# Feed-forward opening of a hybrid decoder step: x in halves, root table ahead, norm rows in pairs on two engines

### What is the reference?

```python
def rmsnorm(x, g):
    xf = x * lax.rsqrt(jnp.mean(x * x, axis=-1, keepdims=True) + EPS)
    return xf * g

def swiglu_ffn(x, g, w_gate, w_up, w_down):          # D_MODEL 1024, D_FF 2816
    h = rmsnorm(x, g)
    return (jax.nn.silu(h @ w_gate) * (h @ w_up)) @ w_down

x += 1/2 * swiglu_ffn(x, ffn1)                        # first feed-forward
x += token_mixer(rmsnorm(x))                          # RG-LRU and gated linear attention
x += cross_attend(rmsnorm(x), mem_k, mem_v)           # 256 memory tokens
x += 1/2 * swiglu_ffn(x, ffn2)                        # second feed-forward
y  = rmsnorm(x, final_norm)
```

### What was edited?

x of group 0 arrives in two transfers of four rows each, and the transfers of the constants and the gains move from SyncE's queue to ScalarE's. A small Sqrt on ScalarE, ahead of everything, loads that table. Five norms (group 0, 1 and 2 of the first feed-forward, 1 and 2 of the second) use `norm_pairs` in place of `norm_rows`: VectorE scales two rows, ScalarE rounds them (`pair_highs`), VectorE subtracts, and TensorE waits pair by pair. For three of these norms the second quad is squared into a second buffer. The column sums and the spread of groups 1 and 2 stand later in TensorE's order, behind weight products, and ScalarE's order in the first body is changed to match.

```diff
--- before.py
+++ after.py
@@ -87,6 +87,7 @@
 
 
 NORMS = {}
+PAIRED = [("ffn1", 0), ("ffn1", 1), ("ffn1", 2), ("ffn2", 1), ("ffn2", 2)]
 AFTER_XA = [("xan", 1), ("xan", 2), ("ffn2", 0)]
 
 
@@ -100,7 +101,7 @@
     elif kind == "fin":
         a = Norm(kind, n, 1, 8, NS[n], 1)
     else:
-        a = Norm(kind, n, 1, 8, NS[n], 2)
+        a = Norm(kind, n, 1, 8, NS[n], 4 if (kind, n) in PAIRED else 2)
     a.index = len(NORMS)
     before = list(NORMS.values())
     a.quads = a.groups * a.rows // 4
@@ -377,6 +378,8 @@
         tile_done, evicted = sem("tile_done"), sem("evicted")
 
         squared, summed, sq_used = sem("squared"), sem("summed"), sem("sq_used")
+        x_half_in, sqrt_ready = sem("x_half_in"), sem("sqrt_ready")
+        rows_out, hi_out = sem("rows_out"), sem("hi_out")
 
         scaled, normed = sem("scaled"), sem("normed")
 
@@ -463,9 +466,13 @@
             elif kind == "fin":
                 eng.wait_ge(x_added, 2 * DOWNS - 3 * KT + KT * (n + 1))
 
-        def squares(kind, q):
-
-            return sq_b if kind == "fin" and q else sq
+        def squares(kind, n, q):
+
+            return sq_b if q and (kind == "fin" or (kind, n) in (("ffn1", 0), ("ffn1", 1), ("ffn2", 1))) else sq
+
+        def pair_rows(n, i):
+
+            return frow[:, 2 * i % 4:2 * i % 4 + 2, TOK - NS[n]:TOK]
 
         def rows_apart(kind, n):
 
@@ -474,12 +481,15 @@
 
         @block.sync
         def _(sp):
+            def load_x_half(h, done):
+                sp.dma_start(x[:, 4 * h:4 * h + 4, tokens(0)], a["x"].rearrange("(k p) t -> p k t", p=P)[:, 4 * h:4 * h + 4, tokens(0)])\
+                  .then_inc(done, 16)
+
             def load_x(n):
                 sp.dma_start(x[:, :, tokens(n)], a["x"].rearrange("(k p) t -> p k t", p=P)[:, :, tokens(n)]).then_inc(x_in[n], 16)
 
-            load_x(0)
-            sp.dma_start(cst[:, :], a["consts"][:, 0:NC_A]).then_inc(const_in, 16)
-            sp.dma_start(vec[:, 0:NV], a["vectors"]).then_inc(const_in, 16)
+            load_x_half(0, x_in[0])
+            load_x_half(1, x_half_in)
 
             def ffn_load(f, it, k):
                 src = [a[f"ffn{f + 1}_{w}"] for w in ("gate", "up", "gate", "up", "down", "down")]
@@ -686,12 +696,17 @@
                         before = [k for k, v in NORMS.items() if v.index == p.index - 1]
                         if before and not rows_apart(*before[0]):
                             act.wait_ge(normed, p.out0)
+                    if kind == "ffn1" and n == 0 and q:
+                        act.wait_ge(x_half_in, 16)
                     if kind == "fin":
                         act.wait_ge(sq_used, p.sq0 + q - 1)
                         act.wait_ge(hid_done, 2 * GATE_UP_STEPS)
+                    elif kind == "ffn1" and p.sq0 + q < 5:
+                        if p.sq0 + q >= 2:
+                            act.wait_ge(sq_used, p.sq0 + q - 1)
                     elif p.sq0 + q:
                         act.wait_ge(sq_used, p.sq0 + q)
-                    nc.scalar.activation(squares(kind, q)[:, :, 0:p.N], norm_source(kind, n, q), ACT.Square).then_inc(squared, 1)
+                    nc.scalar.activation(squares(kind, n, q)[:, :, 0:p.N], norm_source(kind, n, q), ACT.Square).then_inc(squared, 1)
 
             def norm_root(kind, n):
                 p = NORMS[kind, n]
@@ -707,6 +722,15 @@
                 norm_squares(kind, n)
                 norm_root(kind, n)
 
+            def pair_highs(kind, n):
+
+                for i in range(4):
+                    if i < 3:
+                        act.wait_ge(rows_out, 3 * PAIRED.index((kind, n)) + i + 1)
+                    else:
+                        read_wait(act, "rb", kind, n, 0)
+                    nc.scalar.activation(a_hi[n][:, 2 * i:2 * i + 2, :], pair_rows(n, i), ACT.Copy).then_inc(hi_out, 1)
+
             def ffn(f):
                 kinds = (("ffn1", "mix"), ("ffn2", "fin"))[f]
 
@@ -723,22 +747,36 @@
                     if first:
 
                         if f == 0:
-                            norm("ffn1", 0)
+                            norm_squares("ffn1", 0)
+                            ffn_prep(0, 0, 0)
+                            ffn_prep(0, 0, 1)
+                            act.wait_ge(const_in, 32)
+                            norm_root("ffn1", 0)
                             norm_squares("ffn1", 1, (0,))
-                        for k in range(4):
-                            ffn_prep(f, 0, k)
-                            if k == (3 if f else 1):
-                                norm_squares(kinds[0], 1, (1,))
+                            pair_highs("ffn1", 0)
+                            norm_squares("ffn1", 1, (1,))
+                        else:
+                            ffn_prep(1, 0, 0)
+                            ffn_prep(1, 0, 1)
+                            norm_squares("ffn2", 1, (1,))
+                        ffn_prep(f, 0, 2)
+                        ffn_prep(f, 0, 3)
                         norm_root(kinds[0], 1)
-                    step(q0, 0, first)
-                    if first:
+                        step(q0, 0, first)
                         norm_squares(kinds[0], 2, (0,))
-                    for k in (4, 5):
-                        ffn_prep(f, it, k)
-                        if first and k == 5:
-                            norm_squares(kinds[0], 2, (1,))
-                            norm_root(kinds[0], 2)
-                        step(q0, k - 3, first)
+                        pair_highs(kinds[0], 1)
+                        step(q0, 1, first)
+                        norm_squares(kinds[0], 2, (1,))
+                        ffn_prep(f, it, 4)
+                        step(q0, 2, first)
+                        norm_root(kinds[0], 2)
+                        ffn_prep(f, it, 5)
+                        pair_highs(kinds[0], 2)
+                    else:
+                        step(q0, 0, first)
+                        for k in (4, 5):
+                            ffn_prep(f, it, k)
+                            step(q0, k - 3, first)
 
                     if f == 0 and not last:
                         for j in range(3):
@@ -766,7 +804,10 @@
                     body(it, False, False)
                 body(ITS - 1, False, True)
 
-            act.wait_ge(const_in, 32)
+            act.dma_start(cst[:, :], a["consts"][:, 0:NC_A]).then_inc(const_in, 16)
+            act.dma_start(vec[:, 0:NV], a["vectors"]).then_inc(const_in, 16)
+            act.wait_ge(sqrt_ready, 1)
+            nc.scalar.activation(st[:, 1, 0, 0:1], st[:, 0, 0, 0:1], ACT.Sqrt)
             ffn(0)
 
 
@@ -959,7 +1000,7 @@
 
                 p = NORMS[kind, n]
                 dve.wait_ge(squared, p.sq0 + q + 1)
-                buf = squares(kind, q)
+                buf = squares(kind, n, q)
                 link(nc.vector.tensor_tensor(buf[:, 0:2, 0:p.N], buf[:, 0:2, 0:p.N], buf[:, 2:4, 0:p.N], ALU.add))
                 nc.vector.tensor_tensor(buf[:, 0, 0:p.N], buf[:, 0, 0:p.N], buf[:, 1, 0:p.N], ALU.add).then_inc(summed, 1)
 
@@ -1022,6 +1063,33 @@
                     if between and half == 0:
                         between()
 
+            def norm_pairs(kind, n):
+
+                p = NORMS[kind, n]
+                done = 4 * PAIRED.index((kind, n))
+
+                def low(i):
+                    dve.wait_ge(hi_out, done + i + 1)
+                    nc.vector.tensor_tensor(a_lo[n][:, 2 * i:2 * i + 2, :], pair_rows(n, i), a_hi[n][:, 2 * i:2 * i + 2, :].bitcast(F32),
+                                            ALU.subtract).then_inc(normed, 1)
+
+                full_wait(dve, "rb", kind, n, 0)
+                for i in range(4):
+                    if i >= 2:
+                        dve.wait_ge(normed, p.out0 + i - 1)
+                    for r in range(2):
+                        c = GAINS[kind] + 2 * i + r
+                        ins = nc.vector.scalar_tensor_tensor(out=pair_rows(n, i)[:, r, :], in0=x[:, 2 * i + r, tokens(n)],
+                                                             scalar=vec[:, c:c + 1], in1=bank("rb", kind, n, 0)[:, 0:p.N],
+                                                             op0=ALU.mult, op1=ALU.mult)
+                    if i < 3:
+                        ins.then_inc(rows_out, 1)
+                    else:
+                        release(ins, "rb", kind, n, 0)
+                    if i:
+                        low(i - 1)
+                low(3)
+
             def norm_wait_free(kind, n):
 
                 if kind == "mix" and n == 0:
@@ -1052,17 +1120,18 @@
                     for s in range(6):
                         ft, n = ffn_step(first, s)
                         N = NS[n]
-                        if first and s == 0 and f == 0:
-                            norm_head("ffn1", 0)
-                            norm_sum("ffn1", 1, 0)
-                            norm_rows("ffn1", 0, lambda: norm_sum("ffn1", 1, 1))
-                            norm_head("ffn1", 1, ())
```

(38 more changed lines are left out.)

### Where does the old version spend its time?

How to read it: one execution, slowest core, us unless ns; L and a number is a source line. 1 busy time by engine, 2 the same in 40 slices (tenths; PEclk the granted TensorE clock), 3 DMA queues, 4 the chain that set the end, 5 groups by cost and what they waited for, 6 DMA issues and landing times.

```text
span 2539.8 us, 36650 instructions
## 1 busy us (share of the span) xinstructions
PE 2436.4 (96%) x15004; PEld 2363.6 (93%) x15004; DVE 1092.5 (43%) x1747; ACT 465.4 (18%) x647; POOL 467.8 (18%) x199
## 2 busy tenths in 40 slices
PE   4999999999999899999999999998999999999997
PEld 4999999999999889898888999778999999999996
DVE  5544444444443564453633423225444444444435
ACT  3222112212221231411310211212111111111111
POOL 2444344334440000000000000011112211221210
PEclk9999999999999999999999999999999999999998
DMA  4454544445542454555567366651111111011001
GB/s 148 152 205 153 194 182 179 155 170 198 193 162 83 151 183 149 198 201 214 215 224 277 133 215 232 216 183 40 43 50 45 38 50 50 33 50 50 33 34 70
DMA packets 88445, 352.37 MB, mean 139 GB/s; under 512 B 7840, under 2 KB 15408, under 8 KB 78128
## 3 DMA queue, kind: packets, MB, share of 16 engines
q1 hardware_dynamic: 88368, 351.24, 37.9%
HBM read 280.49 MB, written 70.72 MB: 138 GB/s over the span
## 4 chain that ended last, share of the span: by engine, by line
PE 92%; DVE 6%; ACT 1%; issue 1%; DMA 0%; DVEq 0%; ACTq 0%
PE ps L1483 27%; PE ps L1485 27%; PE ps L1484 27%; PE ps L1877 1%; PE ps L1830 1%; PE ps L1501 1%; PE ps L1617 1%; PE ps L1619 1%; PE ps L1618 1%; PE ps L1863 1%; PE ps L1514 1%; PE ps L1703 1%; DVE a_lo L1020 1%; DVE frow L988 1%; DVE sq L963 1%
## 5 line engine op out<-in xcount | busy, mean ns | idle before, releaser
L1483 PE MATMUL ps<-a_hi,w_sb 128*128 128x384 f32 (+1 forms) x2112 | 693.6, 328 | 21.0 <-DVE a_lo L1020 21.0
L1485 PE MATMUL ps<-a_hi,w_sb 128*128 128x384 f32 (+1 forms) x2112 | 691.7, 328 | 0.0
L1484 PE MATMUL ps<-a_lo,w_sb 128*128 128x384 f32 (+1 forms) x2112 | 691.7, 328 | 0.0
L618 POOL TENSOR_TENSOR w_sb<-w_raw,w_sb 128x1024 fp32r<-128x1024 f32 x132 | 319.2, 2427 | 1579.4 <-ACT w_sb L667 1579.4
L1483 PEld LDWEIGHTS ps<-a_hi,w_sb 128*128 128x128 f32 x2112 | 399.3, 189 | 22.7 <-DVE a_lo L1020 22.7
L1484 PEld LDWEIGHTS ps<-a_lo,w_sb 128*128 128x128 f32 x2112 | 399.3, 189 | 0.0
L1485 PEld LDWEIGHTS ps<-a_hi,w_sb 128*128 128x128 f32 x2112 | 399.1, 189 | 0.0
L1084 DVE SCALAR_TENSOR_TENSOR x<-ps,x 128x384 f32<-128x384 f32 (+1 forms) x528 | 279.1, 534 | 204.1 <-PE ps L1485 203.9
L1070 DVE TENSOR_TENSOR hf<-sil,ps 128x384 f32<-128x384 f32 x132 | 70.3, 533 | 665.0 <-ACT sil L719 664.9
L1483 PE MATMUL ps<-h_hi,w_sb 128*128 128x384 f32 (+1 forms) x1056 | 345.4, 327 | 0.0
L1485 PE MATMUL ps<-h_hi,w_sb 128*128 128x384 f32 (+1 forms) x1056 | 344.9, 327 | 0.0
(11 more groups left out here) (231 smaller groups left out, 2674.3 us busy)
## 6 DMA issues: line engine op xcount, KB each, us to landing
w_sb<-split SPq DMA_DIRECT2D x148, 1024.0 KB, 5.2
split<-st_w SPq DMA_DIRECT2D x60, 1024.0 KB, 4.1
st_raw<-in_mix_tiles SPq DMA_DIRECT2D x60, 512.0 KB, 5.8
w_raw<-in_ffn_gate SPq DMA_DIRECT2D x44, 512.0 KB, 3.5
w_raw<-in_ffn_up SPq DMA_DIRECT2D x44, 512.0 KB, 4.4
w_raw<-in_ffn_down SPq DMA_DIRECT2D x44, 512.0 KB, 4.3
kc<-in_cache_k SPq DMA_DIRECT2D x8, 1024.0 KB, 5.2
kc<-in_cache_v SPq DMA_DIRECT2D x8, 1024.0 KB, 4.8
```

The costliest lines, as they stand in the source:

```text
L618: nc.gpsimd.tensor_tensor(w_lo_sb[:, slot_, :], raw[:, slot_, :], w_hi_sb[:, slot_, :].bitcast(F32), ALU.subtract)\
L1483: nc.tensor.matmul(dst, w_h, x_h, start=start, stop=False)
L1484: nc.tensor.matmul(dst, w_h, x_l, start=False, stop=False)
L1485: return nc.tensor.matmul(dst, w_l, x_h, start=False, stop=stop)
```

### How long did it take before?

| | before |
|---|---|
| median of 3 runs | 2539.22 us (2531.58 to 2549.76) |
| profiled execution | 2541.72 us, span 2539.8 us |
| TensorE products busy | 2436.4 us (96%) |
| VectorE busy | 1092.5 us (43%) |
| ScalarE busy | 465.4 us (18%) |
| GpSimd busy | 467.8 us (18%) |
| TensorE busy in 0 to 40 us | 11.31 us |
| granted TensorE clock, 30 to 40 / 40 to 50 / 60 to 70 us | 0.80 / 0.86 / 0.83 |
| start to start of 384-column products, from 38.8 us / from 44.4 us | 0.32 us / 0.17 us |

### Faster or slower?

The edit saved 1.4% of the run time.

The changed kernel takes 2507.34 us (median of 4 runs, 2504.48 to 2511.57), the kernel before 2541.74 us beside it (4 runs, 2531.58 to 2549.76). The ratio is 0.9864, 95% interval 0.9838 to 0.9889: 34.4 us or 1.4% faster. The profiled execution took 2509.42 us, its span is 2506.8 us, 33.0 us under the span before.

The account below looks back on a forecast made before the run. TensorE, busy 96% of the span, was taken to bound the kernel, waiting for VectorE in the two feed-forward openings. 2539 - 25 (first opening) - 10 (second) = 2504 us; predicted 2505 us, range 2492 to 2522.

Parts of the forecast that it names:

- 25 us from the first feed-forward opening: First feed-forward opening: fifth product step ends near 66 instead of 91.0 us, a gain of 25 us.
- nothing elsewhere: Rest of the kernel: nothing later gets more work and the staged weights have slack, so no term.
- this mechanism: Both feed-forward openings: the end moves by the TensorE idle time taken out plus the slow clock behind each gap.
- The root of group 0: First opening: halves, early table and second buffer bring the root 6 us sooner than 18.09 us.
- The first pair: First opening, group 0's rows: first pair ready near 17.5 us, last near 22.5, instead of halves at 28.2 and 38.8.
- Group 0's first tile: First opening: gate and up of group 0 end near 28 us, not 47.7.
- a wait of 2 us: First opening: group 1's second sum and the third and fourth low weights end near 30; TensorE waits about 2 us.
- gaps of 5.3 and 2.7 us: First opening: pairs of groups 1 and 2 keep ahead of the products, removing these gaps and their slow products.
- The fifth step: First opening, fifth product step: end near 66 us instead of 91.0, a gain of 25 us.
- The opposite danger: Every step: loaded ScalarE makes TensorE wait in short gaps, giving back 40 us, about 2545 us; chance of slower 0.03.
- the term that was mis-sized: Second opening: waits of 3.3 and 3.0 us go, plus 1.8 us of slow products per gap: about 10 us.

### Why was the prediction right in the whole and wrong in one term?

The prediction was 2505 us (2492 to 2522): 25 us from the first feed-forward opening, 10 from the second, nothing elsewhere. The kernel took 2507.34 us, 34.4 us under the time before (28 to 41 by the interval). In the two traces the span fell by 33.0 us: 24.2 in the first opening, 5.0 in the second, 3.8 in the stretch between, 0.0 in the ten later bodies of the second feed-forward.

**The main cause: in the first opening TensorE no longer waits for VectorE's rows.** With four rows scaled, rounded and subtracted at a time on VectorE, and all else of the change kept, the opening ended (start of its sixth silu) at 88.25 us; with pairs, rounded on ScalarE, it ended at 73.97; before the change at 98.17. So the pairs are 14.3 of the 24.2 us with the other parts in place. With the pairs but neither the early start nor the later sums of group 1 it ended at 80.56, so they are 17.6 us without them (together with the later sums of group 2 and the second buffer, which were kept). Putting x back into one transfer, with the constants behind it, and dropping the early table cost 4.2 us, putting group 1's sums back between group 0's rows cost 4.2 us, both together 6.6. The whole times give the pairs still more: with four rows at a time the kernel was only 7 us under the kernel before (ratio 0.9971, 0.9953 to 0.9989, 10 runs), with pairs and without the other two parts 33 us (0.9872, 0.9838 to 0.9905). What pairs do shows in TensorE's waits for the low parts of rows up to 110 us, 14.5 us with four rows at a time and 3.9 with pairs, and in the granted clock from 18 to 88 us, 0.93 against 1.00 (the record begins at about 23 us): 384-column products at half clock start 0.32 us apart, otherwise 0.17. The prediction had this mechanism, but gave the parts no weights of their own; expecting an even split afterwards (5 to 8 us for the pairs) was wrong. Handing over two rows in place of four and moving the rounding to ScalarE were never run apart, so how the gain is shared between these two is not shown.

The 24.2 us can be added up from the two traces, as an estimate: the first product starts 9.8 us sooner (18.48 against 28.27), TensorE's waits for rows behind it fall from 12.1 to 0.6 us, and some 21 products behind those waits ran 0.32 instead of 0.17 us apart, about 3.2 us. That makes 24.5.

**The first opening, step by step.** The root of group 0 was to come 6 us sooner: it came 5.1 sooner (13.01 against 18.09 us). The first pair was to be ready near 17.5 us and the last near 22.5: 18.33 and 23.43, each about 1 us late. VectorE began the rows at 15.23 us and had no idle time up to 23.43: four scalings of two rows and four subtractions, one of them behind the next pair's scaling in its order, are 8.2 us of work, and the two forecast times left too little for rounding and subtraction. Group 0's first tile was to end near 28 us, then a wait of 2 us was to come, since group 1's second sum and tile 1's low weights end near 30. The tile ended near 30 us instead, and the wait did not come: GpSimd's low weights ended at 30.65 and the next tile started at 30.71. The two misses of about 2 us cancel, which is luck. Group 1's and group 2's rows were to keep ahead of the products and take away gaps of 5.3 and 2.7 us. Those gaps were 3.4 and 2.4 us as the trace of before shows them (at 63.51 and 85.41 us), and they shrank to under 1 us in all. The fifth step was to end near 66 us: its silu started at 66.73 instead of 90.99. A gain of 25 was forecast and 24.2 came. The opposite danger, that ScalarE with its added rounding lets TensorE wait at every step, did not come: one wait of 1.4 us for a weight in the second opening is all that the traces show of it.

**The second opening, the term that was mis-sized.** The step said that the waits for group 1's rows (3.3 us) and for the sum over its second four rows (3.0) go, with 1.8 us of slow products each, about 10 us. It gained 5.0. The waits for the rows went, but the square of the second quad (four rows), although it writes a buffer of its own, still waited for the column sums of the first quad, and these now stand behind the first 24 products of the opening. ScalarE stood still for 8.1 us ahead of that square, and behind it stood the copies of the third and fourth weights: TensorE waited 1.1 us for the sum and 1.4 for a low weight, and in the 10 us from 1693 us on the granted clock was 0.66 and 31 TensorE instructions ran instead of 62. With that one wait relaxed the opening took 53.46 instead of 58.97 us, 10.5 under the 63.99 of before: in that trace the 10 us of the prediction were there. I had read the order of ScalarE's program, but not what each square waits for.

**Nothing elsewhere, and why the sum still came out.** Between the openings, where the change alters nothing, the traced kernel lost 3.8 us. No run shows that this is a gain of the change. Eight traces (before, the changed kernel twice, five edits of it) have this middle at 1607.1 to 1613.6 us, and the length goes roughly with the time at half clock (1.2 instead of 2.4 GHz) that the trace records there: 58.0 us at half clock in the three traces with 1613.1 to 1613.6, 51.2 in the four with 1609.0 to 1610.2, 41.0 in the one with 1607.1. Half of 58.0 - 51.2 is 3.4 us, near the 3.8; half of 51.2 - 41.0 is 5.1 us, where the lengths differ by only 2 to 3. TensorE's waits there add up to 42 to 44 us in every trace; what differs is which are followed by half clock. The kernel that differs from the changed one only in the second opening had 1613.56. Two stretches of the middle, before and after the change, with granted clocks (the third number from the end) of 0.96 and 0.97:

```profile
810.00:1240.00 430.00, 406.51 (x2569) 374.93 (x2568) 217.18 (x395) 112.32 (x144) 1.35 (x3) 0.96 0.52 184
```

```profile
786.00:1213.00 427.00, 404.25 (x2578) 372.67 (x2577) 218.40 (x398) 112.44 (x144) 1.47 (x3) 0.97 0.53 186
```

That such differences come from execution to execution and not only from kernel to kernel shows in the eight executions of the changed kernel: their spans go from 2502.4 to 2509.7 us, and their mean granted clock from 0.987 to 0.983, the longer the lower.

So of the 33.0 us between the two traces 29.2 lie where the change acts, where the prediction had 35. That the total came so close is in part luck: it needed 3.8 us from a stretch for which nothing was forecast. The medians differ by 34.4 us, and by 36.1 when both kernels were run again; what makes up the rest beyond 29.2 was not traced. The scatter also hides the gain of the relaxed wait: that kernel's median, 2507.86 us, is that of the changed one. Which of the middle's waits is followed by half clock in a given execution was not settled; medians of four runs scatter by more than such a part.

The Trainium skill, page "TensorE: Matmul & The Clock Gate", section "Part 1: The HAM clock gate", says that the number of slow products at a start differs from run to run of one kernel. The traces agree: from its first product on, the changed kernel ran 13 products 0.31 us or more apart in one trace and 17 in the other.

### What carries over to other kernels?

Where one engine's rows feed another's products, hand them over in small pieces and give the rounding to a third engine that has time: here the two together were worth 14.3 of 24.2 us, since a wait removed can also take slow products with it. When work is moved later in one engine's order, look for every wait of other engines on that work, and for what stands behind it in their queues: one needless wait of 8.1 us on ScalarE cost 5.5 us in the traces, half of what an opening had to give. Judge a part of 5 us in 2500 by cutting the traces at common events, not by the medians, and see by its time whether the traced execution is a typical one: with four rows at a time it was 9 us faster than the median.

### What did the runs show of the hardware?

VectorE's additions and subtractions with both inputs in SBUF can grow when GpSimd works beside them: 128x384 took 0.56 us alone and 2.59 to 2.67 us beside a low weight, 128x1280 took 1.49 and 3.53. One rounding of 128x1536 took 3.12 us beside low weights, 0.96 otherwise. The scaling, whose second tensor comes from PSUM, took 2.2 us for four rows in either case (2.18 at 21.22 us before the change, beside a low weight, 2.19 at 34.21 us after it, alone). The Trainium skill, page "SBUF — State Buffer", section "SBUF: two separate sides", says that an instruction with two inputs in SBUF and a GpSimd one that reads SBUF exclude each other for a whole instruction; the rows of the additions and subtractions agree.

In the changed kernel's second opening a gap of 1.1 us and one of 1.4 us, with 0.83 us of column sums between them, were followed by 6.8 us at half clock (granted 0.66 in the 10 us from 1693 us on), while the same products without the gaps ran at 1.00. With the same two gaps other executions show 3.4 us at half clock.

Where a table load stands against the wait of its instruction differed. With x in one transfer and no small Sqrt ahead, the first load ran at 0.74 us in idle time, long before the square that needs it (7.83), while the one for the root began only at 16.04 us, when the wait had ended. In the kernel before it was the other way round: the first load ran at 7.53 us, behind the landing of x, and the one for the root at 14.98 us, ahead of a wait that ended at 18.09. What decides this was not tested. A tiny Sqrt ahead of the work moved the first load's 1.28 us out of the path.
